# First loads reordered, six banks for the first key products, norm row loaded early

## The chip, the cores and the metric

The kernel runs on the 8 cores of one Trainium2 chip, the same program on each, with no exchange between them. The time is that of the slowest core, in microseconds (us) of the device. Each core owns 2,048 of the 16,384 tokens (16 tiles of 128), but for the retention state it also needs a sum over the 112 tiles of the other cores, and works these through itself.

## The reference

One encoder layer over x (16384 x 1024, float32):

```
h = rmsnorm(x) * norm_g
rq, rk, rv, rg, aq, ak, av, ag, mr, ma = split(h @ w_in)
ret = group_norm(retention forward(rq, rk, rv) + retention backward(rq, rk, rv))   # 4 heads, 128 x 256 states
y_r = (silu(rg) * ret) @ w_ret_o
att = windowed attention(rmsnorm(aq), rmsnorm(ak), av, sink)                       # 16 query heads, 4 key heads
y_a = (silu(ag) * att) @ w_attn_o
out = x + (sigmoid(mr) * y_r + sigmoid(ma) * y_a) @ w_out
```

The retention state that enters a core's tokens is a decayed sum of key x value over all tokens before them (forward) or after them (backward).

## The kernel before

The stage that the change touches is the first, about 490 us of the span. For each of the 112 foreign tiles (t = 0 to 111, `NST` of them, `NOWN` = 16 to a group) it makes the key projection and then, instead of values, a product J of x with the weighted keys; J meets the value weights only at the end of the stage. The steps of one tile are these:

- SP (the queue of SyncE) loads x tile t into one of six buffers (`xbuf`, L435), once the square and the cast of tile t - 6 are done.
- ScalarE squares the tile for its norm (`square`, L620) and copies the transposed tile out of PSUM (`copy_xT`, L626). Its order is written out: in turn t it does `copy_xT(t+2)` and then `square(t+5)`.
- VectorE casts the tile to bf16 (`cast`, L970), works out four tiles' row scales at a time (`kscale`, L983 to L990, which waits for the squares of all four), and takes the key product out of PSUM with that scale (`kevac`, L1001). In turn t it does `kevac(t-1)`, `cast(t+2)`, and after every fourth tile `kscale`.
- TensorE in turn t does the key product `kproj(t)` (L1386, eight matmuls of 512 columns, into bank t % 2), from tile 16 on eight matmuls of J for the group before (`jstep`, L1398), and the eight transposes of tile t + 2 (`xtrans`, L1407). From tile 17 on, every second tile comes transposed from memory instead, by a load of the POOL queue (L465).
- VectorE adds a finished pair of `jstep`s into the sum (`jevac`, L1017).

Ahead of this stand the first loads. SP issues, in this order: small vectors (L419), `cvec`, `ctab`, `cmask` (L422), x tile 0 (L423), the two halves of the key weights (L425, 1 MB each), and then x tiles 1 and up. POOL loads `ident`. ScalarE makes exponential tables as soon as the small loads are in (L597 to L606), VectorE combines them into `W_all` (L952 to L964), casts tile 0, scales the key weights (L975) and casts tile 1. TensorE transposes tiles 0 and 1 and only then does `kproj(0)`.

At the end of the stage the core's own 16 tiles and two halo tiles are normed (`own_hn`: L1041 the mean, POOL L474 the power of -0.5, L1049 the product with the norm row `g_tile`), transposed (`own_trans`, L1416), copied (`copy_hT`, L643) and projected (`proj_k`, L1372), between the last 16 `jstep`s. `g_tile` lies where the transposed x tiles were, so POOL loads it only after the last `kproj` (L470, L471). Here too VectorE's order is written out: `own_hn`, `own_hn`, `jevac`, nine times; `jstep(98)` needs the sum of `jevac(47)`, the first of these nine.

Of the kernel before, what the change touches and what calls it, by code (L numbers as in the profile page):

```python
# [102 lines left out]
def build():  # L103
# [64 lines left out]
    g_tile = A(192, 4096, F32)  # L168
# [249 lines left out]
    def prog_sp(e):  # L418
        e.dma_start(out=small_sb[:, 1024:NSMALL], in_=small_d[:, 1024:NSMALL]).then_inc(ld_small, 16)  # L419
        e.dma_start(out=cvec, in_=cvec_d).then_inc(ld_cvec, 16)  # L420
        e.dma_start(out=ctab, in_=const_d[:, 0:256].rearrange("p (n c) -> p n c", n=2)).then_inc(ld_ctab, 16)
        e.dma_start(out=cmask, in_=cmask_d).then_inc(ld_cmask, 16)  # L422
# [36 lines left out]
    def prog_pool(e):  # L459
        e.dma_start(out=ident, in_=const_d[:, CIDX["ident"] * 128:(CIDX["ident"] + 1) * 128]).then_inc(ld_ident, 16)  # L460
        e.wait_ge(ld_cvec, 16)
# [132 lines left out]
    def prog_act(e):  # L594

        e.wait_ge(dv_set, 2)
        e.activation(out=gC, in_=lgrep, func=AF.Exp, scale=128.0).then_inc(ac_set, 1)  # L597
        e.wait_ge(ld_cvec, 16)
        e.activation(out=kdec[:, 0:4], in_=lgrep[:, 0:4], func=AF.Exp, scale=cvec[:, 0:1]).then_inc(ac_set, 1)
        e.activation(out=kdec[:, 4:8], in_=lgrep[:, 4:8], func=AF.Exp, scale=cvec[:, 1:2]).then_inc(ac_set, 1)  # L600
        e.wait_ge(ld_ctab, 16)
        for h in range(4):
            e.activation(out=E1[:, NOWN:NT, h], in_=ctab[:, 0, NOWN:NT], func=AF.Exp,
                         scale=lgrep[:, h:h + 1]).then_inc(ac_set, 1)
            e.activation(out=E2[:, NOWN:NT, h], in_=ctab[:, 1, NOWN:NT], func=AF.Exp,
                         scale=lgrep[:, 4 + h:5 + h]).then_inc(ac_set, 1)  # L606
# [22 lines left out]
        copy_xT(0)  # L629
        square(1)  # L630
# [309 lines left out]
    def prog_dve(e):  # L940
# [3 lines left out]
        e.tensor_copy(out=lgrep, in_=small_sb[:, SM_LG:SM_LG + 8]).then_inc(dv_set, 1)  # L944
        e.tensor_copy(out=sinkv, in_=small_sb[:, SM_SINK:SM_SINK + 16]).then_inc(dv_set, 1)
# [4 lines left out]
        e.tensor_copy(out=grpm, in_=cmask[:, 256:272]).then_inc(dv_set, 1)  # L950
        e.wait_ge(ac_set, 11)
# [13 lines left out]

        def cast(t):
            e.wait_ge(x_in[t % NX], 16 * (t // NX + 1))
            if t >= 2 * NOWN and t % 8 == 0:
                e.wait_ge(jm_done, jslot_free(t))
            e.tensor_copy(out=xb[half_of(t)][:, t % NOWN, :], in_=xbuf[t % NX]).then_inc(cast_done, 1)  # L970

        cast(0)
        for k in range(8):
            e.wait_ge(ld_wkf[k // 4], 16)
            e.tensor_scalar(out=wk_g[:, k, :], in0=wk_f[:, k, :], scalar1=g_pk[:, k:k + 1], scalar2=None,  # L975
                            op0=ALU.mult).then_inc(wk_done, 1)
# [17 lines left out]
        def kevac(t):  # L994
# [4 lines left out]
            if t == NOWN:  # L999
                e.wait_ge(wk_done, 8)  # L1000
            e.tensor_tensor(out=kw[half_of(t)][:, t % NOWN, :].rearrange("p (h c) -> p h c", h=4),  # L1001
                            in0=banks[t % 2].rearrange("p (h c) -> p h c", h=4),
# [18 lines left out]
        cast(1)  # L1021
        kscale(0)
        for t in range(NST):
            if t >= 1:
                kevac(t - 1)
            if t + 2 < NST:
                cast(t + 2)
# [4 lines left out]
            if t >= 31 and t % NOWN == 15:  # L1032
                jevac((t - 19) // 2)
        kevac(NST - 1)

        def own_hn(u):
            t = NST + u
            e.wait_ge(sq_done, t + 1)
            if u >= 4:
                e.wait_ge(rstd_done, u - 3)  # L1040
            e.tensor_scalar(out=ms[:, u % 4:u % 4 + 1], in0=ss[:, 8 + u % 4:9 + u % 4], scalar1=1.0 / DM,  # L1041
                            scalar2=RMS_EPS, op0=ALU.mult, op1=ALU.add).then_inc(ms_done, 1)
# [9 lines left out]
        for i in range(NOWNX // 2):  # L1052
            own_hn(2 * i)
# [315 lines left out]
    def prog_pe(e):  # L1369
# [6 lines left out]
        def kproj(t):  # L1376
# [4 lines left out]
            if t >= 2:  # L1381
                e.wait_ge(kw_done, t - 1)
            for k in range(8):
                if t == 0:
                    e.wait_ge(wk_done, k + 1)
                ins = e.matmul(banks[t % 2], lhsT=xT[t % NXT][:, k, :], rhs=wk_g[:, k, :], start=(k == 0), stop=(k == 7))  # L1386
# [490 lines left out]
```

## Time and profile before

| | us |
|---|---|
| three runs | 1269.43, 1270.18, 1318.22 (median 1270.18) |
| the profiled execution | 1267.27 |
| its span on the slowest core (core 5) | 1265.4 |
| spans of the eight cores | 1262.7 to 1265.4 |
| TensorE busy | 1177.9 (93% of the span) |
| VectorE busy | 710.8 (56%) |
| ScalarE busy | 599.6 (47%) |
| GpSimd busy | 275.6 (22%) |

The profile shows one execution. A row of its timeline gives the start, the duration, the engine, the line, the operation with its tiles and shapes, how many were merged, and in brackets how long the engine had been idle before and what ended that. PE is TensorE, DVE VectorE, ACT ScalarE, POOL GpSimd, SPq the queue of SyncE. A window row gives busy times of the engines in a stretch, the granted clock of TensorE (PEclk, 1.00 is 2.4 GHz and 0.50 is 1.2 GHz), and how busy the DMA engines were.

### The profile page before, as it was taken

The page shows a single profiled execution, that of the slowest core. Times are in us where ns is not written, and L with a number is a line of the kernel's source. Part 1 is how long each engine was busy: PE and PEld are TensorE (multiplying, and loading weights), DVE is VectorE, ACT ScalarE, POOL GpSimd, SP SyncE. Part 2 cuts the span into 40 slices and gives each one's busy share as a digit, 9 for nine tenths or more (in the row PEclk, how much of TensorE's full clock was granted, in tenths as well). Part 3 has the DMA queues.
Part 4 walks back from the last instruction along what each step waited for, and adds up shares of the span by engine and source line. Part 5 has one row for each costly group of instructions (what it writes and reads, how often), then busy time and mean ns, then how long its engine had stood idle before and what let it go on. Part 6 is the DMA issues. An engine that isn't in the chain of part 4 may idle for free.

```text
span 1265.4 us, 23456 instructions; the slowest of 8 cores (1262.7 to 1265.4 us)
## 1 busy us (share of the span) xinstructions
PE 1177.9 (93%) x7164; PEld 589.9 (47%) x7164; DVE 710.8 (56%) x1402; ACT 599.6 (47%) x1043; POOL 275.6 (22%) x272
## 2 busy tenths in 40 slices
PE   3999999999999899897899999889797999999998
PEld 2444444444444455454555655334343444444443
DVE  3555555555655542446555554558577777776233
ACT  5844444444444467464434444346455656564200
POOL 0000010000000111221414131556113323233400
PEclk9999999999999899999999999999799999999999
DMA  8787878887867435604000002400081300000853
GB/s 249 202 209 174 194 191 186 189 194 191 198 181 182 133 103 70 98 7 62 2 1 2 1 2 40 68 7 1 1 116 29 58 2 2 2 2 23 212 216 150
DMA packets 46343, 124.84 MB, mean 99 GB/s; under 512 B 4112, under 2 KB 10896, under 8 KB 46224
## 3 DMA queue, kind: packets, MB, share of 16 engines
q1 hardware_dynamic: 25392, 88.19, 22.1%
q0 software_dynamic: 20832, 35.16, 19.4%
q8 instruction: 63, 1.03, 0.3%
q14 instruction: 56, 0.46, 0.1%
HBM read 149.58 MB, written 8.39 MB: 125 GB/s over the span
## 4 chain that ended last, share of the span: by engine, by line
PE 79%; issue 7%; DVE 7%; ACT 4%; POOL 1%; DMA 1%; DVEq 0%; SPq 0%; ACTq 0%; POOLq 0%
PE ps_all L1372 39%; PE ps_all L1398 15%; PE ps_all L1386 13%; PE ps_all L1725 2%; PE ps_all L1407 2%; PE ps_all L1738 2%; ACT arena L620 1%; DMA arena<-w_in 1%; POOL arena L578 1%; DVE arena L1276 1%; ACT ps_all L877 1%; PE ps_all L1747 1%; DVE arena L1211 1%; PE ps_all L1416 1%; PE ps_all L1553 1%
## 5 line engine op out<-in xcount | busy, mean ns | idle before, releaser
L1372 PE MATMUL ps_all<-arena 128*128 128x512 bf16 (+1 forms) x2832 | 624.7, 371 | 9.2 <-DVE arena L1345 7.3
L1372 PEld LDWEIGHTS ps_all<-arena 128*128 128x128 bf16 x2832 | 266.1, 98 | 277.2 <-issue 24.6
L1398 PE MATMUL ps_all<-arena 128*128 128x512 bf16 x896 | 213.6, 382 | 5.2 <-DVE arena L1017 2.8
L1386 PE MATMUL ps_all<-arena 128*128 128x512 bf16 x896 | 214.3, 383 | 0.0
L626 ACT ACTIVATE arena<-ps_all 128x1024 bf16<-128x1024 bf16 x64 | 65.5, 1024 | 201.6 <-PE ps_all L1407 200.7
L620 ACT ACTIVATE arena<-arena 128x1024 bf16<-128x1024 f32 x130 | 136.7, 1052 | 22.5 <-DVE arena L1041 9.1
L1276 DVE TENSOR_TENSOR arena<-ps_all,arena 128x512 bf16<-128x512 f32 x192 | 123.3, 684 | 36.2 <-ACT ps_all L877 35.3
L1398 PEld LDWEIGHTS ps_all<-arena 128*128 128x128 bf16 x896 | 87.6, 98 | 113.4 <-issue 10.6
L1386 PEld LDWEIGHTS ps_all<-arena 128*128 128x128 bf16 x896 | 85.8, 99 | 92.4 <-issue 3.0
L877 ACT ACTIVATE ps_all<-ps_all 128x512 f32<-128x512 f32 x192 | 104.4, 579 | 40.7 <-PE ps_all L1725 39.7
L1001 DVE TENSOR_TENSOR arena<-ps_all,arena 128x512 bf16<-128x512 f32 x112 | 77.0, 688 | 77.0 <-PE ps_all L1386 77.0
L465 POOL DMA_DIRECT2D arena<-xT x48 | 25.9, 539 | 370.6 <-PE ps_all L1386 370.6
L970 DVE CAST arena<-arena 128x1024 bf16<-128x1024 f32 x112 | 78.2, 699 | 5.0 <-PE ps_all L1398 4.8
L1017 DVE SCALAR_TENSOR_TENSOR arena<-ps_all,arena 128x512 f32<-128x512 f32 x96 | 67.5, 745 | 16.8 <-PE ps_all L1398 16.8
L912 ACT ACTIVATE arena<-ps_all 128x512 f32<-128x512 f32 x64 | 38.2, 597 | 76.4 <-PE ps_all L1372 68.5
L588 POOL TENSOR_TENSOR arena<-arena 128x512 bf16<-128x512 bf16 x32 | 36.9, 1153 | 112.3 <-DVE arena L1337 112.3
L1407 PE MATMUL ps_all<-arena 128*128 128x128 bf16 x512 | 40.3, 223 | 22.6 <-DVE arena L970 22.6
L1725 PE MATMUL ps_all<-arena 64*128 64x512 bf16 x192 | 45.9, 391 | 7.4 <-DVE arena L1276 6.2
L1407 PEld LDWEIGHTS ps_all<-arena 128*128 128x128 bf16 x512 | 34.6, 100 | 38.8 <-issue 25.3
L983 DVE TENSOR_SCALAR arena<-arena 128x4 f32<-128x4 f32 x28 | 4.8, 170 | 81.1 <-ACT arena L620 81.1
L584 POOL TENSOR_TENSOR arena<-arena 128x512 bf16<-128x512 bf16 x32 | 36.7, 1153 | 44.3 <-DVE arena L1327 27.0
L774 ACT ACTIVATE arena<-ps_all 128x512 f32<-128x512 f32 x24 | 14.3, 597 | 61.1 <-PE ps_all L1372 47.1
(146 smaller groups left out, 1166.6 us busy)
## 6 DMA issues: line engine op xcount, KB each, us to landing
arena<-x SPq DMA_DIRECT2D x146, 512.0 KB, 5.1
arena<-xT POOLq DMA_DIRECT2D x48, 256.0 KB, 6.2
out<-arena SPq DMA_DIRECT2D x16, 512.0 KB, 2.6
arena<-w_in POOLq DMA_DIRECT2D x6, 1024.0 KB, 11.6
arena<-w_in POOLq DMA_DIRECT2D x3, 2048.0 KB, 18.5
arena<-w_in POOLq DMA_DIRECT2D x8, 384.0 KB, 11.2
arena<-w_in SPq DMA_DIRECT2D x2, 1024.0 KB, 10.9
arena<-w_ret_o POOLq DMA_DIRECT2D x1, 2048.0 KB, 17.9
```

The costliest lines, as they stand in the source:

```text
L620: e.activation(out=sqs, in_=xbuf[t % NX], func=AF.Square, accum_out=ss[:, c:c + 1]).then_inc(sq_done, 1)
L626: e.activation(out=xT[t % NXT], in_=tp_bf[tr_no(t) % 2], func=AF.Copy).then_inc(hT_done, 1)
L877: e.activation(out=banks[v % 3], in_=banks[v % 3], func=AF.Exp).then_inc(ex_done, 1)
L970: e.tensor_copy(out=xb[half_of(t)][:, t % NOWN, :], in_=xbuf[t % NX]).then_inc(cast_done, 1)
L1001: e.tensor_tensor(out=kw[half_of(t)][:, t % NOWN, :].rearrange("p (h c) -> p h c", h=4), in0=banks[t % 2].rearrange("p (h c) -> p h c", h= ...
L1017: ins = e.scalar_tensor_tensor(out=Jacc[:, d, kk, :], in0=src, scalar=m, in1=Jacc[:, d, kk, :], op0=ALU.mult, op1=ALU.add)
L1276: e.tensor_tensor(out=PT[v % 6].rearrange("p (g t) -> p g t", g=4), in0=banks[v % 3].rearrange("p (g t) -> p g t", g=4), in1=Etab[2 * p + ...
L1372: ins = e.matmul(out, lhsT=lhs(k), rhs=rhs(k), start=(k == 0), stop=(k == n - 1))
L1386: ins = e.matmul(banks[t % 2], lhsT=xT[t % NXT][:, k, :], rhs=wk_g[:, k, :], start=(k == 0), stop=(k == 7))
L1398: ins = e.matmul(banks[2 + c % 2], lhsT=xb[gi % 2][:, j, 128 * kk:128 * (kk + 1)], rhs=kw[gi % 2][:, j, :], start=(j == 0), stop=(j == NOW ...
L1407: ins = e.transpose(out=tp_bf[tr_no(t) % 2][:, k, :], in_=xb[half_of(t)][:, t % NOWN, 128 * k:128 * (k + 1)], identity=ident)
L1725: e.matmul(banks[v % 3], lhsT=kTa[hsl, p, 128 * (qb + kb):128 * (qb + kb + 1)], rhs=qT_dst(qb)[hsl, 4 * p:4 * p + 4, :], start=True, stop= ...
```

## The change

- On SP the four small loads are taken away; it begins with x tile 0 and the two halves of the key weights. POOL issues small, `ident`, `cvec`, `ctab`, `cmask`.
- VectorE: `cast(0)` comes right after the first two small copies, the weights are scaled next (behind a wait for `cmask`), then `cast(1)`; the combining of `W_all` comes after that. Then `cast(2)`, `cast(3)`, `cast(4)`, and up to turn 13 the casts run four tiles ahead instead of two.
- ScalarE makes the exponential tables after `square(0)` and `copy_xT(0)`.
- TensorE does `kproj(0)` before `xtrans(1)`. The key products of tiles 0 to 15 go round six PSUM banks (0, 1, 2, 3, 6, 7) and wait for the copy of tile t - 6 instead of t - 2.
- `g_tile` moves to the place of `hT_halo`, which is free until late, and POOL loads it after the transposed load of tile 27. ScalarE waits for the last `own_hn` before it writes the first halo tile.
- The means of the own tiles (`own_ms`) are taken out of `own_hn`: two are made before the last `kevac`, and the others a pair ahead.

```diff
-    g_tile = A(192, 4096, F32)
+    g_tile = A(32, 4096, F32)
+    def kp_bank(t):
+        return banks[(0, 1, 2, 3, 6, 7)[t % 6]] if t < NOWN else banks[t % 2]
 def prog_sp(e):
-        e.dma_start(out=small_sb[:, 1024:NSMALL], ...).then_inc(ld_small, 16)
-        e.dma_start(out=cvec, in_=cvec_d).then_inc(ld_cvec, 16)
-        e.dma_start(out=ctab, ...).then_inc(ld_ctab, 16)
-        e.dma_start(out=cmask, in_=cmask_d).then_inc(ld_cmask, 16)
 def prog_pool(e):
+        (the same four, small ahead of ident, the others behind it)
+            if t == 28:
+                e.dma_start(out=g_tile, in_=small_d[:, SM_NG:SM_NG + 1024]).then_inc(ld_gt, 16)
-        e.wait_ge(kp_done, NST)
-        e.dma_start(out=g_tile, in_=small_d[:, SM_NG:SM_NG + 1024]).then_inc(ld_gt, 16)
 def prog_act(e):
         square(0)
         copy_xT(0)
+        tables()
         square(1)
         copy_xT(1)
...
+            if u == NOWN:
+                e.wait_ge(hn_done, NOWNX)
 def prog_dve(e):
+        cast(0)
         (sinkv, gkrow; wait for cmask; halov, grpm)
+        e.wait_ge(dv_set, 1)
+        scale_wk(0)
+        scale_wk(1)
+        cast(1)
         e.wait_ge(ac_set, 11)
         (E1, E2, W_all)
-        cast(0)
-        (scale the key weights)
...
-        cast(1)
+        cast(2)
+        cast(3)
+        cast(4)
         kscale(0)
         for t in range(NST):
             if t >= 1:
                 kevac(t - 1)
-            if t + 2 < NST:
+            if t + 4 < NOWN + 2:
+                cast(t + 4) if t >= 1 else None
+            elif NOWN <= t and t + 2 < NST:
                 cast(t + 2)
...
+        own_ms(0)
+        own_ms(1)
         kevac(NST - 1)
...
         for i in range(NOWNX // 2):
+            for u in (2 * i + 2, 2 * i + 3):
+                if u < NOWNX:
+                    own_ms(u)
             own_hn(2 * i)
             own_hn(2 * i + 1)
             jevac(NST // 2 - 9 + i)
 def prog_pe(e):
-            if t >= 2:
+            if t >= NOWN:
                 e.wait_ge(kw_done, t - 1)
+            elif t >= 6:
+                e.wait_ge(kw_done, t - 5)
...
         xtrans(0)
-        xtrans(1)
         for t in range(NST):
             kproj(t)
+            if t == 0:
+                xtrans(1)
```

## Rows read from the trace of the kernel before

**Rows 1.** The page, chain of waits: share of the span by engine and line.

```profile
PE ps_all L1372 39%; PE ps_all L1398 15%; PE ps_all L1386 13%; PE ps_all L1725 2%; PE ps_all L1407 2%; PE ps_all L1738 2%; ACT arena L620 1%; DMA arena<-w_in 1%; POOL arena L578 1%; DVE arena L1276 1%; ACT ps_all L877 1%; PE ps_all L1747 1%; DVE arena L1211 1%; PE ps_all L1416 1%; PE ps_all L1553 1%
```

**Rows 2.** Windows: stretch, length, PE, PEld, DVE, ACT, POOL busy; clock, DMA share, GB/s.

```profile
26.00:27.00 1.00, 1.00 (x4) 0.35 (x3) 0.00 (x0) 1.00 (x2) 0.00 (x0) 0.50 0.66 233
29.07:65.06 35.99, 32.53 (x227) 17.35 (x225) 20.36 (x42) 29.88 (x44) 1.55 (x2) 1.00 0.72 196
100.00:140.00 40.00, 39.70 (x215) 19.07 (x213) 22.77 (x43) 16.30 (x27) 3.25 (x6) 1.00 0.77 178
```

**Rows 3.** Timeline of the first 30 us: start, duration, instruction, idle before.

```profile
1.07 0.38 SPq L419 DMA_DIRECT2D arena<-small  x1
2.91 0.43 SPq L423 DMA_DIRECT2D arena<-x  x1
8.43 0.63 DVE L952 TENSOR_TENSOR arena<-arena 128x448 f32<-128x448 f32 x1 [1.49 <-ACT arena L605]
10.99 0.69 DVE L970 CAST arena<-arena 128x1024 bf16<-128x1024 f32 x1 [0.17 <-DVE arena L962]
16.42 1.67 DVE L975 TENSOR_SCALAR arena<-arena 128x512 bf16<-128x512 f32 x4 [1.99 <-DMA arena<-w_in]
18.84 1.01 PE L1407 MATMUL ps_all<-arena 128*128 128x128 bf16 x8 [6.00 <-DVE arena L970]
19.65 3.35 PE L1386 MATMUL ps_all<-arena 128*128 128x512 bf16 x8
...
23.34 1.06 ACT L620 ACTIVATE arena<-arena 128x1024 bf16<-128x1024 f32 x1
...
29.07 2.06 PE L1386 MATMUL ps_all<-arena 128*128 128x512 bf16 x8
```

**Rows 4.** Landing: second weight half (chain); x tiles 1 and 2; POOL's transposed loads (L465).

```profile
3.86 12.47 DMA arena<-w_in
...
L435 SPq DMA_DIRECT2D arena<-x x2: 892/1003/1114, 4.4 to 5.6; - x2
...
DMA to landing us min/median/max: 13.2/13.9/14.6
...
DMA to landing us min/median/max: 4.1/6.2/9.6
```

**Rows 5.** Timeline of tiles 4 to 16, without the jsteps.

```profile
32.03 1.02 ACT L626 ACTIVATE arena<-ps_all 128x1024 bf16<-128x1024 bf16 x1 [0.60 <-PE ps_all L1407]
...
39.40 1.02 ACT L626 ACTIVATE arena<-ps_all 128x1024 bf16<-128x1024 bf16 x1
...
41.57 1.02 ACT L626 ACTIVATE arena<-ps_all 128x1024 bf16<-128x1024 bf16 x1
...
43.81 0.17 DVE L983 TENSOR_SCALAR arena<-arena 128x4 f32<-128x4 f32 x1 [1.36 <-ACT arena L620]
...
46.91 1.02 ACT L626 ACTIVATE arena<-ps_all 128x1024 bf16<-128x1024 bf16 x1 [1.10 <-PE ps_all L1407]
...
65.06 1.89 PE L1398 MATMUL ps_all<-arena 128*128 128x512 bf16 x8 [0.67 <-DVE arena L1001]
```

**Rows 6.** Timeline where the own tiles begin (24 matmuls are jsteps 95 to 97).

```profile
416.68 5.34 PE L1398 MATMUL ps_all<-arena 128*128 128x512 bf16 x24
...
421.79 1.28 DVE L1049 SCALAR_TENSOR_TENSOR arena<-arena 128x1024 bf16<-128x1024 f32 x1 [4.01 <-DMA arena<-small]
...
425.14 1.40 DVE L1017 SCALAR_TENSOR_TENSOR arena<-ps_all,arena 128x512 f32<-128x512 f32 x2
...
426.69 3.57 PE L1398 MATMUL ps_all<-arena 128*128 128x512 bf16 x8 [2.76 <-DVE arena L1017]
...
435.45 1.89 PE L1398 MATMUL ps_all<-arena 128*128 128x512 bf16 x8
```

**Rows 7.** Timeline: the last own_hn, and the copy of the first halo tile.

```profile
481.06 1.28 DVE L1049 SCALAR_TENSOR_TENSOR arena<-arena 128x1024 bf16<-128x1024 f32 x1 [0.86 <-POOL arena L474]
...
485.18 1.02 ACT L643 ACTIVATE arena<-ps_all 128x1024 bf16<-128x1024 bf16 x1
```

More of the change, by code:

```diff
@@ L459, in prog_pool @@
     def prog_pool(e):
+        e.dma_start(out=small_sb[:, 1024:NSMALL], in_=small_d[:, 1024:NSMALL]).then_inc(ld_small, 16)
         e.dma_start(out=ident, in_=const_d[:, CIDX["ident"] * 128:(CIDX["ident"] + 1) * 128]).then_inc(ld_ident, 16)
+        e.dma_start(out=cvec, in_=cvec_d).then_inc(ld_cvec, 16)
+        e.dma_start(out=ctab, in_=const_d[:, 0:256].rearrange("p (n c) -> p n c", n=2)).then_inc(ld_ctab, 16)
+        e.dma_start(out=cmask, in_=cmask_d).then_inc(ld_cmask, 16)
         e.wait_ge(ld_cvec, 16)
@@ L594, in prog_act, with tables @@
     def prog_act(e):
[L596 to L606, printed above, removed]
+        def tables():
+            e.wait_ge(dv_set, 2)
+            e.activation(out=gC, in_=lgrep, func=AF.Exp, scale=128.0).then_inc(ac_set, 1)
+            e.wait_ge(ld_cvec, 16)
+            e.activation(out=kdec[:, 0:4], in_=lgrep[:, 0:4], func=AF.Exp, scale=cvec[:, 0:1]).then_inc(ac_set, 1)
+            e.activation(out=kdec[:, 4:8], in_=lgrep[:, 4:8], func=AF.Exp, scale=cvec[:, 1:2]).then_inc(ac_set, 1)
+            e.wait_ge(ld_ctab, 16)
+            for h in range(4):
+                e.activation(out=E1[:, NOWN:NT, h], in_=ctab[:, 0, NOWN:NT], func=AF.Exp,
+                             scale=lgrep[:, h:h + 1]).then_inc(ac_set, 1)
+                e.activation(out=E2[:, NOWN:NT, h], in_=ctab[:, 1, NOWN:NT], func=AF.Exp,
+                             scale=lgrep[:, 4 + h:5 + h]).then_inc(ac_set, 1)
         def square(t):
@@ L944, in prog_dve, with cast, scale_wk @@
         e.tensor_copy(out=lgrep, in_=small_sb[:, SM_LG:SM_LG + 8]).then_inc(dv_set, 1)
+        def cast(t):
+            e.wait_ge(x_in[t % NX], 16 * (t // NX + 1))
+            if t >= 2 * NOWN and t % 8 == 0:
+                e.wait_ge(jm_done, jslot_free(t))
+            e.tensor_copy(out=xb[half_of(t)][:, t % NOWN, :], in_=xbuf[t % NX]).then_inc(cast_done, 1)
+        def scale_wk(hf):
+            e.wait_ge(ld_wkf[hf], 16)
+            for k in range(4 * hf, 4 * hf + 4):
+                e.tensor_scalar(out=wk_g[:, k, :], in0=wk_f[:, k, :], scalar1=g_pk[:, k:k + 1], scalar2=None,
+                                op0=ALU.mult).then_inc(wk_done, 1)
+        cast(0)
         e.tensor_copy(out=sinkv, in_=small_sb[:, SM_SINK:SM_SINK + 16]).then_inc(dv_set, 1)
@@ L964, in prog_dve @@
         e.wait_ge(dv_set, 10)
[L966 to L970, printed above, removed]
-        cast(0)
[L973 to L976, printed above, removed]
         def kscale(b):
@@ L1001, in kevac @@
             e.tensor_tensor(out=kw[half_of(t)][:, t % NOWN, :].rearrange("p (h c) -> p h c", h=4),
-                            in0=banks[t % 2].rearrange("p (h c) -> p h c", h=4),
+                            in0=kp_bank(t).rearrange("p (h c) -> p h c", h=4),
                             in1=kws[:, t % 8, :].unsqueeze(2).to_broadcast([128, 4, 128]),
@@ L1019, in jevac, with own_ms @@
             ins.then_inc(je_done, 1)
-        cast(1)
+        def own_ms(u):
+            t = NST + u
+            e.wait_ge(sq_done, t + 1)
+            if u >= 4:
+                e.wait_ge(rstd_done, u - 3)
+            e.tensor_scalar(out=ms[:, u % 4:u % 4 + 1], in0=ss[:, 8 + u % 4:9 + u % 4], scalar1=1.0 / DM,
+                            scalar2=RMS_EPS, op0=ALU.mult, op1=ALU.add).then_inc(ms_done, 1)
+        cast(2)
+        cast(3)
+        cast(4)
         kscale(0)
@@ L1385, in kproj @@
                     e.wait_ge(wk_done, k + 1)
-                ins = e.matmul(banks[t % 2], lhsT=xT[t % NXT][:, k, :], rhs=wk_g[:, k, :], start=(k == 0), stop=(k == 7))
+                ins = e.matmul(kp_bank(t), lhsT=xT[t % NXT][:, k, :], rhs=wk_g[:, k, :], start=(k == 0), stop=(k == 7))
             ins.then_inc(kp_done, 1)
```

7 lines of the change are left out of this document (removed).

## The prediction, made blind

> **What bounds the kernel now.** I read the chain of waits first [rows 1]: nearly all that is named is TensorE, the projections of L1372 alone 39%, and the two lines of the first stage, L1398 and L1386, another 28%. So only work that lets TensorE start earlier, or takes an idle stretch out of it, can show in the time. The windows then say where it is idle [rows 2]. From tile 16 on it is not: 39.70 of 40 us busy between 100 and 140. Before that, between 29.07 and 65.06, it is busy for 32.53 of 35.99 us, and ScalarE for 29.88. Two other places cost more: the head before 29 us [rows 3], and the passage to the own tiles at 422 us [rows 6]. From tile 16 to the last foreign tile, and from the own tiles on, each stage starts when TensorE gets there, so I take it that a microsecond won ahead of tile 16 or at the passage arrives whole at the end.
>
> **The head.** TensorE now transposes tile 1 at 18.84 and starts kproj(0) at 19.65, because tile 1 lands 13.2 us after its issue at 4.4, at 17.6, behind 2 MB of weights whose second half lands at 16.33 [rows 3, 4]. Taking four loads off SP brings the load of tile 0 from 2.91 to 1.07, so everything on SP comes 1.84 us earlier. The transfers themselves follow each other as before, so I shift their landings by the same: second half of weights 14.5, tile 1 15.8, tile 2 (issued at 5.6, landed 14.6 later, at 20.2) 18.4.
>
> - VectorE scales the second half in 1.67 us [rows 3]: 14.5 to 16.2. kproj(0) follows it factor by factor and is done at about 16.7. cast(1), 0.69, ends at 16.9; the transposes of tile 1 run 17.1 to 18.1, its copy to 19.2.
> - The W_all work used to be covered by the load of tile 0. It now lies between cast(1) and cast(2): from 8.43 to the cast at 10.99 it takes 2.56 us [rows 3]. So cast(2) runs 19.5 to 20.2, and the transposes of tile 2, which stand ahead of kproj(1) in TensorE's order, 20.4 to 21.4. This is the new wait of the head. Its cover is gone, and I charge it in full.
> - kproj(1) at the low pace takes 3.35 as kproj(0) does at 19.65 [rows 3]: 21.4 to 24.7; transposes of tile 3 to 25.4. ScalarE has squares 2, 3, 4 after the copy of tile 1 (1.24 us apart, the last began at 23.34 before [rows 3]): done at 22.9, copy of tile 2 to 23.9. So kproj(2) starts at 25.4 instead of 29.07: 3.7 us won.
>
> The tables now come between copy_xT(0) (about 10.5) and square(1) (15.8). They are eleven short activations that fit the 5 us; a table load or two more would still be covered, as the copy of tile 1 can't begin before 18.1. If the cover went, each us late would be one on this chain.
>
> **The small loads on POOL.** POOL issues five loads, one after the other from about 1.6 us, the last by about 4.5. None of them was issued there before except ident; the nearest rows are POOL's own transposed loads, 4.1 to 9.6 us to land [rows 4]. By these bounds cmask lands between 8.6 and 14.1, ctab a half us before. I take 10.7 (the median, 6.2): scaling the first half waits for both cmask and weights that land at 10.9, so nothing is lost. At the late end both halves are scaled from 14.1 to 17.5 and everything behind is 1.3 us later. At the early end nothing is gained, as the weights decide.
>
> A rule of the Trainium skill speaks against this edit. The page "SBUF — State Buffer", section "SBUF: two separate sides", says that GpSimd can't write the descriptors of its own loads while VectorE runs certain wide operations (a float32 copy among them), and advises to issue such loads from SP or ACT. By the trace no wide operation of VectorE is running when POOL issues these five: cast(0) needs tile 0, about 7.5 us. By that rule the sum stays as it is if the five are issued by 4.5, and is 1.3 us smaller, the late end above, if they are held until cast(0) is over.
>
> **Tiles 2 to 16.** Within a group of four, a tile costs ScalarE 2.17 us (copies at 39.40 and 41.57) and it has no idle time; TensorE's transposes and kproj take the same, 0.45 + 1.73. But every fourth tile kscale waits 1.36 us for a square (43.81), the cast behind it is late, then the transposes, and ScalarE itself idles 1.10 (46.91) [rows 5]. Thirteen turns of ScalarE from the copy of tile 4 at 32.03 would end at 32.03 + 12 x 2.17 + 2.06 = 60.1; jstep(0), 1.9 us behind the last, would begin at 62.0 and began at 65.06: 3.0 us lost in three such stalls [rows 5]. With casts four ahead the stall (1.4 us) is shorter than the lead (two tiles, 4.3 us), and six banks keep kproj from waiting for kevac. So the 3.0 goes; what is late next is ScalarE itself, at 2.17 a tile, and that stays. The transfers have to follow: 0.52 MB in 2.17 us is 242 GB/s, against 196 at a share of 0.72 in this stretch and 233 at 0.66 in a busier one [rows 2]; I take it as free, with the other end (the stalls stay, as waits for x) in the range. The start of the thirteen turns moves by what kproj(2) does, less some slack: 3.6. jstep(0) moves from 65.06 to about 58.5. **Head and first tiles: 6.6.**
>
> **The passage.** VectorE is ready at 417.78 and waits 4.01 for the norm row; then come two norms, a jevac at 425.14, and jstep(98) at 426.69 after 2.76 idle [rows 6]. With the row there and the first two means done: two further means 0.3, two norms 1.28 each, jevac 1.40: done at 422.1. TensorE's 24 matmuls end at 422.02, the transposes of the first own tile take 0.45, so jstep(98) starts at 422.5: 4.2 won. In the trace the engine stood idle for most of 422.0 to 426.7 and then worked at the lower clock: from 426.69 to 435.45 it does 3 x 8 matmuls and two transposes, 8.76 us, for which full pace asks 3 x 1.73 + 2 x 0.45 = 6.1 [rows 5, 6]. Without the idle time these 2.7 go too. **6.9 together.** Behind it a pair of tiles gives VectorE 7.8 us (a jstep, a projection and transposes are 3.9 on TensorE) and it needs some 4.5, so no new wait forms.
>
> **Edits at nothing.** The load of g_tile at tile 28: one issue on POOL, whose next transposed load waits for TensorE anyway, and 0.5 MB where the DMA share is 0.77 [rows 2]. The halo copy's wait: the last norm ends at 482.3 and the copy starts at 485.18 [rows 7], 2.8 us of cover, and the norms only get earlier. SP's later loads see the same waits.
>
> **Sum.** 6.6 + 6.9 = 13.5. The profiled execution took 1267.27 (span 1265.4 and 1.9 around it) and would take 1253.8. The median shown is 2.9 above the profiled one, and the near run 2.2; I put the changed kernel's runs at 1256.
>
> **Rivals.**
> - **The first tiles don't speed up** (0.15): x arrives at the old pace, or the small loads come at their late end. For: the DMA engines are the busiest in just this stretch, and it is asked for a fifth more. Against: SP is held by the squares and casts, not by transfers. It costs 3.0, or 1.3 + some of it: 1259 to 1261.
> - **The passage keeps a wait** (0.10): jevac(47) comes to 422.1 by my reckoning, the time that TensorE needs it; a square or a POOL power that is late by some us brings back the idle time and then the low clock. It costs 2 to 6: 1258 to 1262.
> - **Slower, by the clock** (0.04): TensorE's work at the head is in pieces now, and if the clock stays at the lower level for the following tiles, each costs 3.4 + 0.9 = 4.3 instead of 2.17 [rows 2, 3]. From six such tiles on the gain of 13.5 is gone; all thirteen would cost 27: 1270 - 13.5 + 27 = 1283. Against: after 18.84 the trace shows the full pace again at 29.07, and in the new order TensorE works on without a pause from about 20.4.
> - **Nothing arrives** (0.05): a later stage turns out to be set by something that doesn't move, the DMA of the weights for it. Against: those are issued by the stage before. 1267 to 1270.
>
> **Numbers.** My forecast (a gain of 11 to 17) has 0.66. Predicted 1256; the range goes from 1250 (3 us more at the head than I sum, and the runs nearer to the profile) to 1263, which takes in the first two rivals and leaves out the others. A change of 2%, about what a measurement of this kernel can tell from none, is 25 us: only the clock on all tiles comes near it on the slow side, and no case on the fast side. Faster 0.03, the same 0.94, slower 0.03.
>
> **What would show it.** In the trace after: kproj(0) done by 17, the transposes of tile 2 at about 20.4 behind the W_all work, kproj(2) at 25.4; copies of L626 2.17 apart without the 1.10 at every fourth; the first L1398 at 58.5; no idle time over 1 us and no clock of 0.50 at the passage, 13.5 us earlier on the whole. The prediction is wrong if the copies keep their stalls, if L1398 waits for L1017 at the passage, or if the end moves by another amount than the last jstep does.

## The result, and the profile after

| | before | after |
|---|---|---|
| runs, us | 1269.22, 1269.43, 1270.18, 1318.22 | 1256.84, 1257.51, 1257.58, 1257.83 |
| median | 1269.81 | 1257.55 |
| ratio | | 0.9904, 95% interval 0.9885 to 0.9924 |
| profiled execution | 1267.27 | 1257.51 |
| spans of the eight cores | 1262.7 to 1265.4 | 1252.1 to 1255.5 |

The change makes the kernel 1% faster: 12.3 us between the medians, 12.2 between the means without the run at 1318, 9.8 between the two profiled executions. Runs that were slowed by a disturbance of a whole die, as the one at 1318, are left out of all ratios, and of the medians in the tables and texts below.

The chain of waits of the changed kernel is that of before [rows 1] with other line numbers; L1399, L1427 and L1415 are the lines that were L1372, L1398 and L1386. Its row names the same two bounds, the projections and the first stage:

```profile
PE ps_all L1399 40%; PE ps_all L1427 15%; PE ps_all L1415 12%; PE ps_all L1755 2%; PE ps_all L1436 2%; PE ps_all L1768 2%; ACT arena L625 2%; DMA arena<-w_in 1%; POOL arena L582 1%; DVE arena L1303 1%; ACT ps_all L885 1%; PE ps_all L1777 1%; DVE arena L1238 1%; PE ps_all L1583 1%; PE ps_all L1445 1%
```

**Where the time came from.** For six points of the program I took the start of the instruction on each of the eight cores, from the view that lists one line's instructions, and averaged them. The last two columns are how much earlier the changed kernel is, and what of it each stretch brought.

| mean of eight cores, us | before | after | earlier | gained in the stretch |
|---|---|---|---|---|
| first jstep (tile 16) | 64.38 | 59.12 | 5.26 | 5.3 |
| last kproj | 415.88 | 410.93 | 4.95 | -0.3 |
| last jstep | 477.80 | 467.23 | 10.57 | 5.6 |
| first score product of the attention stage | 894.76 | 883.61 | 11.15 | 0.6 |
| last score product | 1155.80 | 1146.06 | 9.74 | -1.4 |
| end of the span | 1263.83 | 1254.16 | 9.67 | -0.1 |

So the two places of the prediction are there, 5.3 and 5.6 us, and something gives 1.4 back in the attention stage, in which no line was changed. The trace shown of before was its quickest execution: profiled once more (before_again, below), its end stood at 1264.7 on the mean of the cores instead of 1263.8.

**The head.** The timeline of the changed kernel, core 0, first 30 us. It answers to [rows 3]:

```profile
1.06 0.38 SPq L423 DMA_DIRECT2D arena<-x  x1
...
9.63 0.17 DVE L951 COPY arena<-arena 128x8 f32<-128x8 f32 x1 [9.63 <-DMA arena<-small]
...
13.61 0.17 DVE L971 COPY arena<-arena 128x2 f32<-128x2 f32 x1 [2.93 <-DMA arena<-cmask]
...
15.76 1.68 DVE L963 TENSOR_SCALAR arena<-arena 128x512 bf16<-128x512 f32 x4 [0.26 <-DMA arena<-w_in]
...
17.11 1.06 ACT L625 ACTIVATE arena<-arena 128x1024 bf16<-128x1024 f32 x1 [0.44 <-DMA arena<-x]
...
20.51 1.97 DVE L958 CAST arena<-arena 128x1024 bf16<-128x1024 f32 x3 [0.17 <-DVE arena L988]
...
21.45 1.01 PE L1436 MATMUL ps_all<-arena 128*128 128x128 bf16 x8 [2.26 <-DVE arena L958]
22.26 3.62 PE L1415 MATMUL ps_all<-arena 128*128 128x512 bf16 x8
...
26.52 2.15 PE L1415 MATMUL ps_all<-arena 128*128 128x512 bf16 x7
```

SP issues tile 0 at 1.06 instead of 2.91, but tile 1's square still begins at 17.11, when the tile lands; on the mean of the cores at 17.80, against 17.95 before. On the mean of the cores tile 0 landed at 5.1 instead of 9.0 and the first half of the weights at 11.0 instead of 12.9, but the scaling of that half now waits for `cmask` (14.0), and the second half landed at 16.3 instead of 16.5, tile 1 at 17.7 instead of 17.8. What the head waits for last did not come earlier. Between tiles 2 and 16 the three stalls of [rows 5] are gone. Same kernel and core, a kscale in the middle (it waits as long as before, at 40.19, and the cast behind it comes at 41.60, but the copies keep their pace of 2.17 us):

```profile
37.96 1.02 ACT L631 ACTIVATE arena<-ps_all 128x1024 bf16<-128x1024 bf16 x1
...
40.14 1.02 ACT L631 ACTIVATE arena<-ps_all 128x1024 bf16<-128x1024 bf16 x1
40.19 0.17 DVE L997 TENSOR_SCALAR arena<-arena 128x4 f32<-128x4 f32 x1 [1.36 <-ACT arena L625]
...
41.60 0.68 DVE L958 CAST arena<-arena 128x1024 bf16<-128x1024 f32 x1
...
42.31 1.02 ACT L631 ACTIVATE arena<-ps_all 128x1024 bf16<-128x1024 bf16 x1
```

**The passage.** The timeline of the changed kernel where the own tiles begin, core 0; it answers to [rows 6]. The 24 matmuls end at 416.76, the transposes follow, jstep(98) starts at 417.04 with no idle time ahead of it, and all run at full pace:

```profile
411.42 5.34 PE L1427 MATMUL ps_all<-arena 128*128 128x512 bf16 x24
...
412.49 2.47 DVE L1073 SCALAR_TENSOR_TENSOR arena<-arena 128x1024 bf16<-128x1024 f32 x2
...
414.88 1.40 DVE L1031 SCALAR_TENSOR_TENSOR arena<-ps_all,arena 128x512 f32<-128x512 f32 x2
...
416.60 0.61 PE L1445 MATMUL ps_all<-arena 128*128 128x128 bf16 x8
417.04 1.89 PE L1427 MATMUL ps_all<-arena 128*128 128x512 bf16 x8
...
423.12 1.89 PE L1427 MATMUL ps_all<-arena 128*128 128x512 bf16 x8
```

The last row is the jstep that stood at 435.45 in [rows 6].

### The profile page after: what moved, and what is told of

It reads as the page before. It is cut to its first block, busy times and chain, and to the rows that moved or that the text cites. A ratio compares the mean times of both kernels' runs of the same rounds, so it can differ in the third digit from the quotient of the medians.

```text
span 1255.5 us, 23316 instructions; the slowest of 8 cores (1252.1 to 1255.5 us)
## 1 busy us (share of the span) xinstructions
PE 1171.5 (93%) x7033; PEld 590.6 (47%) x7164; DVE 710.1 (57%) x1402; ACT 599.3 (48%) x1043; POOL 286.9 (23%) x276
## 4 chain that ended last, share of the span: by engine, by line
PE 79%; issue 7%; DVE 6%; ACT 4%; POOL 1%; DMA 1%; DVEq 0%; ACTq 0%; SPq 0%; POOLq 0%
PE ps_all L1399 40%; PE ps_all L1427 15%; PE ps_all L1415 12%; PE ps_all L1755 2%; PE ps_all L1436 2%; PE ps_all L1768 2%; ACT arena L625 2%; DMA arena<-w_in 1%; POOL arena L582 1%; DVE arena L1303 1%; ACT ps_all L885 1%; PE ps_all L1777 1%; DVE arena L1238 1%; PE ps_all L1583 1%; PE ps_all L1445 1%
## 5 line engine op out<-in xcount | busy, mean ns | idle before, releaser
L1399 PE MATMUL ps_all<-arena 128*128 128x512 bf16 (+1 forms) x2748 | 614.3, 371 | 14.9 <-DVE arena L1372 7.4
L1399 PEld LDWEIGHTS ps_all<-arena 128*128 128x128 bf16 x2832 | 267.0, 98 | 278.7 <-issue 27.5
L1415 PE MATMUL ps_all<-arena 128*128 128x512 bf16 x872 | 212.2, 384 | 3.0 <-DVE arena L963 1.7
L1427 PE MATMUL ps_all<-arena 128*128 128x512 bf16 x873 | 209.9, 379 | 4.1 <-DVE arena L1015 2.9
L625 ACT ACTIVATE arena<-arena 128x1024 bf16<-128x1024 f32 x130 | 136.7, 1052 | 11.2 <-DVE arena L1040 3.8
L1427 PEld LDWEIGHTS ps_all<-arena 128*128 128x128 bf16 x896 | 87.1, 98 | 109.6 <-issue 5.7
L1415 PEld LDWEIGHTS ps_all<-arena 128*128 128x128 bf16 x896 | 85.7, 99 | 95.6 <-issue 6.5
L920 ACT ACTIVATE arena<-ps_all 128x512 f32<-128x512 f32 x64 | 38.2, 597 | 77.3 <-PE ps_all L1399 68.5
L1436 PE MATMUL ps_all<-arena 128*128 128x128 bf16 x512 | 40.7, 225 | 14.0 <-DMA arena<-consts 11.7
L530 POOL TENSOR_TENSOR arena<-arena 128x4 f32<-128x4 f32 x16 | 16.2, 1012 | 123.7 <-DVE arena L1165 123.7
```

The costliest lines, as they stand in the source:

```text
L625: e.activation(out=sqs, in_=xbuf[t % NX], func=AF.Square, accum_out=ss[:, c:c + 1]).then_inc(sq_done, 1)
L1399: ins = e.matmul(out, lhsT=lhs(k), rhs=rhs(k), start=(k == 0), stop=(k == n - 1))
L1415: ins = e.matmul(kp_bank(t), lhsT=xT[t % NXT][:, k, :], rhs=wk_g[:, k, :], start=(k == 0), stop=(k == 7))
L1427: ins = e.matmul(banks[2 + c % 2], lhsT=xb[gi % 2][:, j, 128 * kk:128 * (kk + 1)], rhs=kw[gi % 2][:, j, :], start=(j == 0), stop=(j == NOW ...
L1436: ins = e.transpose(out=tp_bf[tr_no(t) % 2][:, k, :], in_=xb[half_of(t)][:, t % NOWN, 128 * k:128 * (k + 1)], identity=ident)
```

## Experiments: the two parts alone

**head_only.** The changed kernel, with the passage put back:

```diff
-    g_tile = A(32, 4096, F32)
+    g_tile = A(192, 4096, F32)
-            if t == 28:
-                e.dma_start(out=g_tile, ...)
+        e.wait_ge(kp_done, NST)
+        e.dma_start(out=g_tile, ...)
...
-        own_ms(0)
-        own_ms(1)
         kevac(NST - 1)
```

> The changed kernel with the norm row's place, its late load and the order of the means put back as before; the new head and the six banks stay. Theory A (the two places add up, and a gain ahead of tile 16 arrives whole): the first L1427-like jstep about 5.3 us earlier than before on the mean of the cores, the passage as before, 1264.0 to 1265.0 where the kernel before takes 1269.8. Rival (the passage absorbs it, since TensorE waits there for VectorE and a load): the last jstep less than 3 us earlier, 1267 or more. Rival of the clock (the attention stage gives back 1.4 us only because of when it starts): 1.4 us more than theory A says, and that stage 262.5 us long instead of 261.0.

**passage_only.** The kernel before, with the early norm row, the means made ahead and the halo copy's wait, and nothing else.

> The kernel before with only the early norm row, the halo copy's wait and the means made ahead. Theory A: jstep(0) as before at 64.4 (mean of the cores), no idle time over 1 us and no clock of 0.50 at the passage, 5.6 us won there: 1264.0 to 1265.0. Rival (its gain needed the earlier head): under 3 us. If the attention stage's 1.4 us come from the moved place of the norm row, or from the changed queues, they are seen here as well (stage 262.5 us long); if from its start time, it may be either.

| | median, us | ratio to before (95%) | first jstep | last kproj to last jstep | attention stage |
|---|---|---|---|---|---|
| before | 1269.8 | 1 | 64.38 | 61.9 | 261.05 |
| head_only | 1264.8 | 0.9960 (0.9944 to 0.9975) | 59.62 | 62.2 | 262.65 |
| passage_only | 1263.2 | 0.9951 (0.9938 to 0.9965) | 64.35 | 56.3 | 261.7 |
| changed kernel | 1257.6 | 0.9904 (0.9885 to 0.9924) | 59.12 | 56.3 | 262.5 |

The head brings 5.1 us, within what theory A said (its first jstep is 4.7 earlier, for 5.3), and the passage 6.6, some 0.8 more. They add up as far as the runs can tell: 11.7 together, where the changed kernel brings 12.3, and the ratios of the two multiply to 0.991, inside the interval of 0.9904. Neither needs the other, and the passage absorbs nothing of the head (62.2 and 61.9 us in it).

## Experiments: what the head's gain is made of

**short_lead.** The changed kernel with two banks, and the casts two ahead:

```diff
-        cast(2)
-        cast(3)
-        cast(4)
         kscale(0)
...
-            if t + 4 < NOWN + 2:
-                cast(t + 4) if t >= 1 else None
-            elif NOWN <= t and t + 2 < NST:
+            if t + 2 < NST:
                 cast(t + 2)
```

> The changed kernel with two banks instead of six and casts two tiles ahead instead of four (cast(2) is then made in turn 0 behind kscale(0)). Theory A (kscale's wait for a square holds back the cast that TensorE needs next, and the lead of four hides it): 3.0 us of stalls in tiles 4 to 16 come back, copies of L631 in fours with an idle 1.1 us, jstep(0) near 62.5, 1260.5 to 1261.5. Rival (the stall is that of kproj on its bank, and the head's order alone gives the gain): the same time whether or not the casts lead.

**two_banks.** Only the banks undone (`kp_bank` returns `banks[t % 2]`, kproj waits for `kw_done` t - 1); the casts stay four ahead.

> The changed kernel with two banks for all key products; the casts stay four ahead. Theory A: kproj(t) then waits for kevac(t-2), and every fourth kevac stands behind a kscale that waits 1.4 us for a square; TensorE has the transposes to do meanwhile, so 0 to 0.3 us for each of three, jstep(0) 59.1 to 60.0, 1257.5 to 1258.6. Rival (the banks are what removes the stalls): as short_lead.

short_lead took 1264.2 us (0.9959, 0.9947 to 0.9971) and its first jstep is at 66.20: 7.1 us later than with the lead, and 1.8 later than in the kernel before. two_banks took 1257.5 (0.9904, 0.9890 to 0.9918), first jstep at 59.41. The two differ only in the lead of the casts, so the lead is worth 6.8 us in the new order of the head, more than the 5.3 that the whole head gained: without it the new order loses. Whether the lead alone, in the old order, would bring as much was not run. The six banks are worth nothing that can be measured (0.3 us at the first jstep, with 0.2 between two executions of the changed kernel, 59.12 and 59.34). short_lead was dearer than either theory had it. From the copy of tile 4 to the first jstep it takes 33.0 us, as before, against 29.85: these 3.2 are the stalls of theory A, put at 3.0. The other 3.9 are lost by the copy of tile 4 (33.17 instead of 29.27); there cast(2) stands behind W_all and kscale(0), which is the likely cause and was not separated. Its timeline shows the stall as [rows 5] do, from the kscale's wait for a square, through the cast, to TensorE's transposes:

```profile
46.40 0.17 DVE L997 TENSOR_SCALAR arena<-arena 128x4 f32<-128x4 f32 x1 [1.36 <-ACT arena L625]
...
47.80 0.68 DVE L958 CAST arena<-arena 128x1024 bf16<-128x1024 f32 x1
...
48.74 0.61 PE L1429 MATMUL ps_all<-arena 128*128 128x128 bf16 x8 [0.82 <-DVE arena L958]
```

**loads_back.** The changed kernel with the four small loads on SP again, ahead of tile 0.

> The changed kernel with the four small loads back on SP ahead of x tile 0, as before; everything else of the change stays. Theory A (what x tile 1 and the second half of the weights wait for is transfer rate, not their place in the queue: x tile 1's square begins at 17.9 on the mean of the cores before and 17.8 after the change): square(1) at 17.6 to 18.3, jstep(0) within 0.6 us of the changed kernel's 59.1, 1257.0 to 1258.2. Rival (the prediction's step: all that SP loads comes 1.84 us later again): square(1) at 19.5, jstep(0) at 61, 1259.3.

It took 1258.2 us (0.9911, 0.9897 to 0.9925); the first jstep is at 58.94, tile 1's square at 17.88 on the mean, and on core 0 at 17.27, still the moment at which the tile lands:

```profile
17.27 1.06 ACT L625 ACTIVATE arena<-arena 128x1024 bf16<-128x1024 f32 x1 [2.02 <-DMA arena<-x]
```

The order of the first loads, the part that names the change, brings nothing.

**act_loads.** The changed kernel with the same four issued by ScalarE's queue.

> The changed kernel with small, cvec, ctab and cmask issued by ScalarE's queue instead of POOL's (ident stays on POOL). Theory A (what holds the head is the second half of the weights and x tile 1, that is the transfers, and not how the small loads are issued): cmask lands by 7 instead of 13.5, but kproj(2) and jstep(0) move by less than 0.5 us, 1257.0 to 1257.8. Rival (the late small loads on POOL cost the head its 1.3 us, by holding the scaling of the first half): jstep(0) 1.0 to 1.3 us earlier, 1256.3.

1258.3 us (0.9909, 0.9895 to 0.9923), first jstep at 59.39. Theory A's outcome, though not by its path: cmask came hardly earlier, at 13.8 us on the mean of the cores instead of 14.0. The DMA issues of its first 20 us (KB each, us from issue to landing) show it on the ScalarE queue, ACTq, at 11.2 us; on POOL's queue in the changed kernel it was 9.6:

```profile
arena<-w_in SPq DMA_DIRECT2D x2, 1024.0 KB, 12.8
arena<-cmask ACTq DMA_DIRECT2D x1, 137.0 KB, 11.2
arena<-consts ACTq DMA_DIRECT2D x1, 128.0 KB, 10.6
arena<-small ACTq DMA_DIRECT2D x1, 81.0 KB, 4.2
```

The queue is not without effect: on the mean `small` landed at 6.1 us from ScalarE's queue and at 9.65 from POOL's, `cvec` at 9.1 and 12.3. But the larger part of the delay is common to both. On SP, ahead of the 2.5 MB of tile 0 and the weights, `small` landed at 3.05 and `cmask` at 6.8 (loads_back). That the large loads beside them are the cause is the likeliest reading; no run takes the large loads away.

**late_wall.** The changed kernel with the W_all work behind cast(4):

```diff
         cast(1)
-        (E1, E2, W_all)
         cast(2)
         cast(3)
         cast(4)
+        (E1, E2, W_all)
         kscale(0)
```

> The changed kernel with the W_all work put behind cast(4), ahead of kscale(0), so that it no longer lies between cast(1) and cast(2). Theory A (this work is the new wait of the head, 2.56 us): the transposes of tile 2 start 1.5 to 2.5 us earlier, jstep(0) 1.5 to 2.5 us earlier, 1255.0 to 1256.0 against 1257.5 of the changed kernel. Rival (x tiles 2 and 3 land no earlier, transfers bound the head): under 0.7 us, and cast(2) waits for its load.

1257.6 us (0.9904, 0.9891 to 0.9918), first jstep at 58.51, 0.6 us earlier. The rival's size, but not its cause. The timeline of core 3 shows kproj(1) much earlier, and then TensorE waiting for a copy that ScalarE makes only after squares 2, 3 and 4:

```profile
20.91 1.89 PE L1415 MATMUL ps_all<-arena 128*128 128x512 bf16 x8
...
24.04 1.00 ACT L631 ACTIVATE arena<-ps_all 128x1024 bf16<-128x1024 bf16 x1
...
25.18 1.89 PE L1415 MATMUL ps_all<-arena 128*128 128x512 bf16 x8 [1.93 <-ACT arena L631]
```

The copy of tile 2 begins at 24.52 on the mean here, and at 24.30 in the changed kernel. From the landing of tile 1, about 17.8, ScalarE has little idle time left: up to the first jstep 2.6 us here and 3.3 in the changed kernel, where the kernel before had 8.3. 19 squares of 1.24 and 16 copies of 0.93 are 38.4 us, which ends at 56.2; the first jstep comes 1.9 behind, at 58.1. late_wall is within 0.4 of that bound, and the changed kernel within 1.0.

**x1_early.** late_wall, with x tile 1 issued ahead of the second half of the weights, and cast and transposed ahead of kproj(0).

> late_wall with x tile 1 issued ahead of the second half of the weights, and tile 1 cast and transposed ahead of kproj(0). Theory A (up to tile 16 ScalarE is the bound, and it starts its row of squares and copies when x tile 1 lands, at 17.8 in all the kernels so far; 19 squares of 1.24 and 16 copies of 0.93 from there give 56.3, and jstep(0) 1.9 behind it 58.2): square(1) at 12 to 14, its 1.24 and the copy's 0.93 done before the second half of the weights lands, kproj(0) 1 to 2 later, jstep(0) 1 to 2 us earlier than in late_wall (58.5), 1255.6 to 1256.6. Rival (the weights are the bound, and anything put ahead of their second half is paid in full): jstep(0) 1.5 to 2.5 us later, 1259 or more.

Its runs took 1255.95 and 1257.14 (0.9893, 0.9874 to 0.9912); the interval takes in the changed kernel's 0.9904. The first jstep is at 58.08. The gain over late_wall is 0.4 us at that point and not 1 to 2: square(1) begins at 17.50 on the mean and not at 12 to 14. In the timeline of core 6 ScalarE is by then held by the small loads: `ident` lets the first transposes start only at 13.43, and the exponential tables run until 18.

```profile
13.43 1.01 PE L1438 MATMUL ps_all<-arena 128*128 128x128 bf16 x8 [13.43 <-DMA arena<-consts]
14.54 1.02 ACT L633 ACTIVATE arena<-ps_all 128x1024 bf16<-128x1024 bf16 x1 [7.03 <-PE ps_all L1438]
...
18.17 1.06 ACT L627 ACTIVATE arena<-arena 128x1024 bf16<-128x1024 f32 x1
```

So the test of the bound was spoiled by a second wait that came at nearly the same time, and theory A stands on late_wall's trace. What this run does show is that the rival is wrong: the second half of the weights landed at 18.4 on the mean instead of 16.5 and kproj(0) began at 18.9 instead of 15.1, and the first jstep came no later for it. No version here is faster than the changed kernel by more than its measurement can tell.

## Experiments: what the passage's gain is made of

**no_ms.** The changed kernel with each mean again right ahead of its norm (`own_ms(2i)`, `own_hn(2i)`, `own_ms(2i+1)`, `own_hn(2i+1)`).

> The changed kernel with each mean made right ahead of its norm, as before; the norm row still comes early. Theory A (two waits stood in a row at the passage: the row's load, 4.0 us, and the POOL powers between the norms, two of about 0.8): jstep(98) 1.4 to 1.9 us later than in the changed kernel, 1258.9 to 1259.5 where that takes 1257.6. Rival 1 (the row alone did it): same as the changed kernel within 0.4. Rival 2 (what idle time is left brings the lower clock back, 2.7 us more): 1261 or more.

**no_gtile.** The changed kernel with the norm row at its old place, loaded after the last kproj.

> The changed kernel with the norm row back at its old place and loaded after the last kproj; the means are still made ahead. Theory A (the row is the bound of the passage, and the means made ahead save only what the POOL powers cost behind it): DVE waits 4 us for the row again, jstep(98) 0.8 to 1.3 us earlier than with nothing changed there, 1263.5 to 1264.4 where head_only took 1265.0. Rival (the means and powers were the bound): 1260 or less.

| | median, us | ratio to before (95%) | last kproj to last jstep |
|---|---|---|---|
| neither (head_only) | 1264.8 | 0.9960 (0.9944 to 0.9975) | 62.2 |
| means ahead (no_gtile) | 1263.5 | 0.9948 (0.9935 to 0.9961) | 60.05 |
| row early (no_ms) | 1259.9 | 0.9918 (0.9904 to 0.9932) | 57.7 |
| both (changed kernel) | 1257.6 | 0.9904 (0.9885 to 0.9924) | 56.3 |

Two waits stood in a row, as theory A has it. no_ms loses 1.4 us at the passage; its timeline shows TensorE waiting for the jevac behind the second norm, which itself waited 0.81 for POOL's power:

```profile
415.25 1.29 DVE L1071 SCALAR_TENSOR_TENSOR arena<-arena 128x1024 bf16<-128x1024 f32 x1 [0.81 <-POOL arena L478]
...
418.00 1.89 PE L1424 MATMUL ps_all<-arena 128*128 128x512 bf16 x8 [1.17 <-DVE arena L1031]
```

Idle time of 1.17 us did not bring the lower clock: the jstep took 1.89. no_gtile keeps the row's wait, and saves more than I expected of it, 2.1 us instead of 0.8 to 1.3. The idle time is shorter (1.80 ahead of jstep(98), where [rows 6] have 2.76), and the clock fell at the passage on three of its cores, on seven in head_only. Its cores without a fall took 59.0 to 59.4, the one of head_only 59.9, so the shorter wait is 0.5 to 0.9 of the 2.1 and the clock is the rest. In the same way, of the row's 4.5 us (62.2 to 57.7) some 2.2 are the wait and the rest the clock, an estimate from that one core (59.9 to 57.7). The slowest core of no_gtile is one of the three:

```profile
417.39 2.48 DVE L1071 SCALAR_TENSOR_TENSOR arena<-arena 128x1024 bf16<-128x1024 f32 x2 [3.76 <-DMA arena<-small]
...
421.34 3.29 PE L1425 MATMUL ps_all<-arena 128*128 128x512 bf16 x8 [1.80 <-DVE arena L1029]
```

## Experiments: the attention stage

**before_again** and **after_again.** Both kernels, unchanged, profiled once more.

> The kernel before, unchanged, profiled once more. In the trace shown of it the attention stage (first to last score product, L1725) takes 261.05 us on the mean of the cores, and in the changed kernel's 262.5; the profiled execution of before was 2.5 us quicker than its other runs. Theory A (this is variation from one execution to the next, and that trace was a quick one): 262 to 263 here too, and 1269 to 1270 in all. Rival (the change gives back 1.4 us in the attention stage): 261.0 to 261.2 again.

> The changed kernel, unchanged, profiled once more. Theory A (the lower clock for 3.4 us, about 60 us into the attention stage, belongs to this kernel and not to one execution): the stage takes 262.3 to 262.9 again on nearly all cores. Rival (it comes and goes from one execution to the next): 261.0 on some or all.

before_again took 1269.78 in the execution profiled; its attention stage 261.0 on the mean (260.5 to 261.3). after_again took 1258.92; its stage 262.6 (261.6 to 263.2). So the 1.4 us belong to the kernels and not to one execution, and my theory A of before_again fell. With the new head in a kernel (ten kernels, eleven executions) the stage took a mean of 262.3 to 263.0; in passage_only 261.7, with one core at 262.9. The start of the stage doesn't select it: head_only's cores begin it between 887.3 and 892.6 and take 262.4 to 263.0, passage_only's begin between 887.6 and 891.2 and seven of them take 261.4 to 261.7.

A part of it is the clock. The windows of the changed kernel, core 0, 60 us into the stage: the clock falls to 1.2 GHz between 944 and 950, one projection takes 3.4 instead of 1.9, and the clock is back after that:

```profile
944.00:946.00 2.00, 1.23 (x12) 0.56 (x9) 1.64 (x4) 1.15 (x3) 0.01 (x1) 0.80 0.00 0
946.00:948.00 2.00, 1.78 (x5) 0.61 (x4) 1.28 (x3) 0.00 (x0) 1.64 (x1) 0.50 0.00 0
948.00:950.00 2.00, 2.00 (x20) 0.95 (x19) 1.21 (x2) 1.42 (x3) 0.00 (x0) 0.84 0.04 8
```

In the kernel before, the same stretch of work (core 5, 60 us into its stage) is as full of idle time, and the clock stays:

```profile
954.00:956.00 2.00, 1.32 (x18) 0.87 (x17) 1.28 (x3) 1.68 (x4) 1.57 (x1) 1.00 0.00 0
956.00:958.00 2.00, 1.42 (x7) 0.71 (x8) 1.82 (x5) 0.75 (x2) 0.42 (x1) 1.00 0.00 0
958.00:960.00 2.00, 1.37 (x17) 0.62 (x14) 1.28 (x4) 1.38 (x3) 1.21 (x1) 1.00 0.04 8
```

Just ahead of it TensorE pauses for 0.8 to 1.0 us between the projections in both kernels, each time for the same line of VectorE (L1345 before, L1372 after).

But the clock is the smaller part. Only five of the eight cores of the changed kernel have this fall. Cores 4 and 6 have none, as the window of core 4 shows, and their stages are the longest, 262.9 us:

```profile
900.00:1145.00 245.00, 231.64 (x1759) 107.87 (x1758) 183.91 (x342) 146.05 (x276) 69.37 (x58) 1.00 0.19 27
```

What all eight cores have in common is VectorE. It pauses for 0.35 us longer than before at certain instructions, the same on every core to within 0.02 us. One is this, first on core 5 of the kernel before, then on core 4 of the changed one:

```profile
941.82 0.69 DVE L1296 TENSOR_TENSOR arena<-ps_all,arena 128x512 bf16<-128x512 f32 x1 [0.17 <-DVE arena L1292]
```

```profile
930.27 0.69 DVE L1323 TENSOR_TENSOR arena<-ps_all,arena 128x512 bf16<-128x512 f32 x1 [0.53 <-DVE arena L1319]
```

This pause is 0.17 us on all cores of the two executions of before and of passage_only, and 0.53 to 0.54 on all cores of the eleven executions with the new head. Others went the other way (at one reciprocal from 0.52 to 0.17).

To weigh the two, take the stretch from the thirteenth weight load for a score product, when the low clock at the start of the stage is over, to the last one. It holds the same work in all kernels:

| stretch, us per core | without a fall of the clock in it | with one |
|---|---|---|
| before, before_again (16 cores) | 244.7 to 244.9 | none |
| passage_only (8) | 244.8 to 244.9 | 245.9 (one core) |
| the eleven executions with the new head (88) | 245.8 to 246.1 (29 cores) | 246.5 to 247.4 (59 cores) |

So 1.0 to 1.3 us come with the new head on every core without any fall, and a fall adds about 0.9. On the mean of the changed kernel this stretch is 1.7 us longer than before, of which 1.1 are without the clock; the start of the stage gives 0.3 back, as the low clock there is shorter on six cores. That the pauses of VectorE make the 1.1 is argued from their size and from their being on all cores, and no run takes them away. Why VectorE pauses at other instructions in a kernel whose lines of this stage are unchanged, and why the clock falls in one kernel and not in another, is open.

## Why the prediction was right, and where it was not

The median came out at 1257.55; 1256 was forecast with a range of 1250 to 1263. Of its mechanisms both main ones hold, and several of its steps don't.

- **"Everything on SP comes 1.84 us earlier"** failed. The second half of the weights landed at 16.3 on the mean (15.6 to 17.0) and not at 14.5, tile 1 at 17.7 and not 15.8. The cores moved 252 to 263 GB/s between 1.06 and 17 us, 233 to 248 before: the transfers start earlier, tile 0 and the first half land earlier, but what the head waits for last lands when it did, and loads_back shows that the order makes no difference to the first jstep.
- **The W_all work, 2.56 us charged "in full"** failed. late_wall takes it off and wins 0.6. I had the copy of tile 2 behind three squares in the same list, at nearly the same time, and did not ask what stays if the one I named goes.
- **kproj(2) 3.7 us earlier** was too much, for these two reasons and the one that follows: the copies of tiles 2 and 4, which frame it, begin 1.7 and 2.1 us earlier on the mean.
- **The stalls, 3.0 us**: right. From the copy of tile 4 to the first jstep the stretch is 3.2 us shorter (33.05 to 29.85 on the mean), by the lead of the casts, as short_lead shows. "Six banks keep kproj from waiting for kevac" is empty: two_banks takes the same time. The head as a whole was put at 6.6 and brought 5.3.
- **The small loads on POOL**: 7.9 to 9.6 us to land on core 0, at the late end of the bounds; cmask at 13.6 there, where 10.7 was taken. kproj(0) was to be done by 17 and wasn't (its last factors run with the second half of the weights, and it ends at 18.3). It costs nothing at the first jstep, since act_loads, late too, and loads_back end at the same first jstep. The rule that I weighed (the Trainium skill, "SBUF — State Buffer", section "SBUF: two separate sides") does not explain the lateness: no wide VectorE operation ran before 9.78, all five were issued by 4.5 at 0.55 to 0.72 us each, and cmask from ScalarE's queue was as late. Its advice holds in this much, that `small` and `cvec` landed 3 us earlier from there.
- **The passage, 6.9**: right on core 5, on which it was worked out (63.4 us from the last kproj to the last jstep before, 56.3 after), too much for the mean, 5.6. The other cores had 60.1 to 62.8, as the clock fell on six of the eight, for 3.4 or 6.8 us. The two without a fall took 60.1 and 60.2, so the wait was worth 3.8 (4.2 was taken), and the lower clock 1.8 on the mean and 3.2 on core 5. The term that was mis-sized is the 2.7 for the lower clock. Taking a time from the slowest core gives that core's bad luck to the change.
- **"A microsecond won [...] arrives whole at the end"** failed by 1.4 us, in the attention stage. The trace of before gave no sign of it. Some 1.1 us are there without any fall of the clock, with pauses of VectorE that moved; the rest is a fall as in the third rival, but of 0.9 us on some cores and not 27, and at a place that the change doesn't touch.
- **The level of the runs**: the forecast added 2.2 to 2.9 us to the profiled execution of before, which makes a base of 1269.5. That was right: 24 runs of before in the batches of the experiments have a mean of 1269.8. The gain to set beside the 13.5 is so the 12.3 between runs. But the steps that the traces show bring only 9.7, as the profiled execution of before was its quickest. Over these runs and the four of the changed kernel the mean core gained 11.1 us and the slowest 12.4: before, the slowest core stood 2.9 above the mean, and after 1.6, which fits a passage that now takes 56.3 us on every core. The forecast counted on neither, so that 1256 came out near is in part luck: a head 1.3 too large, a passage 1.3 too large for the mean and 1.4 lost in the attention stage, against a spread between the cores that the change also took away.

Of the rivals, the passage kept no wait, the first tiles did speed up, and the clock cost nothing beyond its part of the 1.4. The norms were done 4.9 us before the halo copy begins (2.8 in the kernel before), and the load of the norm row at tile 28 shows nowhere (the stretch from the first jstep to the last kproj is 351.5 us before and 351.8 after; passage_only, which has the load, 351.55).

## What to carry to other kernels

Where an engine's list holds an operation that waits for a slow partner (here kscale for a square) ahead of one that feeds the bottleneck engine, let the feeding one run ahead by more than the wait; without that lead the new head was slower than the old one, while more banks and another order of loads were worth nothing. A small load that an instruction needs at a stage's start belongs anywhere earlier in free memory, and the waits behind it are then the next to see to: here the row was worth 4.5 us, half of it by the clock that fell behind the wait, and the means made ahead 1.4 more. Before charging an operation to the path, take it out on paper and ask what else is ready at the same time; and work out a gain on several cores, not on the slowest.

## What the runs showed of the hardware

- Issuing the first loads 1.84 us earlier landed the first two earlier (tile 0 by 4.0 us, the first half of the weights by 2.0) and the next two hardly (second half 0.2, x tile 1 0.15 on the mean of the cores). In all kernels in which x tile 1 stands behind both halves of the weights, its square begins at 17.8 to 18.6 us, whether small loads stand ahead of it, on POOL or on ScalarE's queue.
- A load of 137 KB issued beside these landed 9.6 us after its issue from POOL's queue and 11.2 from ScalarE's (the slowest core of each); in the kernel before, issued ahead of them on SP, the same one took 4.2. One of 81 KB took 7.9, 4.2 and 1.9.
- TensorE's clock fell for 3.4 us in the middle of the attention stage, after pauses of 0.8 to 1.0 us, on 59 of 88 cores with the new head, on one of 8 in passage_only and on none of 16 in the kernel before. Such a fall cost about 0.9 us. An idle time of 1.17 us at the passage (no_ms) left it at full pace on all cores, one of 1.80 (no_gtile) on five of eight.
- VectorE pauses of 0.35 us can move to other instructions of an unchanged stage when the program ahead of it changes: 0.17 us became 0.53 at the same instruction on all eight cores, in every kernel with the new head. The stage took 1.0 to 1.3 us longer at full clock.
